# Hybrid attention/Fourier encoder layer on one core: order of the attention blocks, of three waits, and of two projection groups

**Profile.** How to read it: one execution, slowest core, us unless ns; L and a number is a source line. 1 busy time by engine, 2 the same in 40 slices (tenths; PEclk the granted TensorE clock), 3 DMA queues, 4 the chain that set the end, 5 groups by cost and what they waited for, 6 DMA issues and landing times.

```text
span 974.2 us, 12198 instructions
## 1 busy us (share of the span) xinstructions
PE 951.8 (98%) x4442; PEld 790.5 (81%) x4442; DVE 791.9 (81%) x1159; ACT 489.2 (50%) x740; POOL 277.6 (29%) x261
## 2 busy tenths in 40 slices
PE   7999998999999999999999999999999999999996
PEld 6888887787888788888888888888888878888885
DVE  6675587895796799888888897898978779997698
ACT  6575576897303664455445445544555565333200
POOL 2400326775860000001101100100000199790032
PEclk9999999999999999999999999999999999999998
DMA  9335144808231224555563654655526895564212
GB/s 315 93 67 173 28 126 154 278 1 232 114 131 44 87 68 108 133 145 119 119 172 95 143 144 105 155 137 119 137 81 236 346 353 189 195 233 173 108 66 108
DMA packets 110811, 142.08 MB, mean 146 GB/s; under 512 B 21163, under 2 KB 72319, under 8 KB 110752
## 3 DMA queue, kind: packets, MB, share of 16 engines
q1 hardware_dynamic: 104352, 129.69, 40.0%
q0 software_dynamic: 5184, 9.44, 7.2%
q10 hardware_dynamic: 1216, 2.17, 0.7%
HBM read 112.18 MB, written 47.97 MB: 164 GB/s over the span
## 4 chain that ended last, share of the span: by engine, by line
PE 81%; DVE 7%; ACT 4%; issue 3%; DMA 3%; SPq 1%; POOL 0%; DVEq 0%; ACTq 0%; POOLq 0%
PE ps L793 26%; PE ps L795 26%; PE ps L794 26%; DMA db_raw<-in_w_down 2%; ACT prob L2092 1%; DVE prob L1507 1%; DVE bn L1289 1%; DVE acc L1854 1%; DVE pTl L1286 1%; ACT pTh L1904 1%; PE ps L1142 1%; PE ps L828 1%; DVE db_lo L1286 1%; DMA acc<-in_x_prompt 0%; SPq L598 0%
## 5 line engine op out<-in xcount | busy, mean ns | idle before, releaser
L793 PE MATMUL ps<-db_hi,ga_hi 128*128 128x512 f32 x252 | 98.2, 390 | 0.5 <-DVE db_lo L1286 0.5
L795 PE MATMUL ps<-db_hi,ga_lo 128*128 128x512 f32 x252 | 98.1, 389 | 0.0
L794 PE MATMUL ps<-db_lo,ga_hi 128*128 128x512 f32 x252 | 98.1, 389 | 0.0
L793 PE MATMUL ps<-x1h,wa_hi 128*128 128x512 f32 x192 | 75.6, 394 | 0.0
L2214 ACT ACTIVATE hc<-U,taps 128x512 f32<-128x512 f32 x60 | 48.7, 813 | 53.5 <-DVE U L1689 41.4
L795 PE MATMUL ps<-x1h,w_lo 128*128 128x512 f32 x192 | 74.8, 389 | 0.0
L794 PE MATMUL ps<-x1l,wa_hi 128*128 128x512 f32 x192 | 74.7, 389 | 0.0
L1904 ACT ACTIVATE ga_hi<-ga_raw 128x1536 fp32r<-128x1536 f32 x21 | 31.3, 1491 | 66.0 <-DMA db_raw<-in_w_down 29.5
L2219 ACT ACTIVATE hc<-hc 128x512 f32<-128x512 f32 x44 | 27.9, 633 | 70.8 <-DVE hc L1706 70.8
L738 POOL TENSOR_TENSOR acc<-acc,gain_bc 128x1024 f32<-128x1024 f32 x12 | 37.9, 3158 | 82.7 <-ACT bias_bc L1904 82.7
L1286 DVE TENSOR_TENSOR ga_lo<-ga_raw,ga_hi 128x1536 fp32r<-128x1536 f32 x21 | 48.0, 2284 | 15.4 <-ACT ga_hi L1904 15.4
(11 more groups left out here) (321 smaller groups left out, 2962.3 us busy)
## 6 DMA issues: line engine op xcount, KB each, us to landing
w_raw<-in_w_up SPq DMA_DIRECT2D x44, 512.0 KB, 4.8
ga_raw<-gs_scratch SPq DMA_DIRECT2D x21, 768.0 KB, 4.7
ts_scratch<-in_w_down SPq DMA_DIRECT2D x12, 768.0 KB, 15.2
gs_scratch<-gsum SPq DMA_DIRECT2D x9, 1024.0 KB, 4.6
db_raw<-ts_scratch SPq DMA_DIRECT2D x12, 768.0 KB, 6.0
db_raw<-in_w_down SPq DMA_DIRECT2D x9, 768.0 KB, 7.7
ts_scratch<-in_w_down POOLq DMA_DIRECT2D x18, 256.0 KB, 5.0
gs_scratch<-gated SPq DMA_DIRECT2D x9, 512.0 KB
```

The costliest lines, as they stand in the source:

```text
L793: pe.matmul(out, whi, xhi, start=start, stop=False, skip_group_check=onto)
L794: pe.matmul(out, whi, xlo, start=False, stop=False, skip_group_check=onto)
L795: return pe.matmul(out, wlo, xhi, start=False, stop=stop, skip_group_check=onto)
```

**Old kernel.**

- median of 3 runs: 976.9 us (976.08 to 976.94)
- profiled execution: 976.0 us, span 974.2 us, mean granted TensorE clock 0.997
- busy share of the span: PE 98%, PEld 81%, DVE 81%, ACT 50%, POOL 29%
- chain that ended last: PE 81%, DVE 7%, ACT 4%, DMA 3%
- attention, 16 units: about 153 to 234 us from the start

**Computes.**

```python
h = x @ w_in                      # q (8 heads x 64) | k, v (2 kv heads x 64) | f (4 groups x 128)
# windowed attention, per 128-query block i, over the key blocks i-1, i, i+1 that exist:
logits = einsum('bqkgd,bjkd->bkgqj', q_blk, k_blk) * scale + bias      # bias from a shared table
m = maximum(max(logits), sink); p = exp(logits - m)
probs = p / (sum(p) + exp(sink - m))
out = einsum('bkgqj,bjkd->bqkgd', probs, v_blk)
four = fourier_mix(f, w_f)        # DFT over positions and channels, then a linear map
mix = concat(rms_norm(attn), rms_norm(four)) @ w_o
x = layer_norm(ALPHA * x + mix);  x = layer_norm(ALPHA * x + conv_ffn(x))
```

**Modification.** The order of `PAIRS` puts block 3 of the first sequence between the two heavy pairs of the second half, so that units 10, 11 are light and 12, 13 heavy (before: 10, 11 heavy, 12, 13 light). `WO_UNITS` goes from (3, 4, 10, 12) to (4, 5, 10, 11). Ahead of the loop `logits(1, 0)` and `logits(1, 1)` go ahead of `four_low(6)` and `st_low(11)`, and `four_high(7)` goes behind `st_high(11)`; in iteration 1 `proj_high(11)` and `proj_low(11)` go one head earlier. `out_four(0)` and `out_four(1)` go to the end of iterations 14 and 15, behind `weigh_values`, and use banks 5 and 2 (before: 2 and 5), with the waits that belong to them.

```diff
-PAIRS = ((0, 0), (1, 0), (0, 1), (1, 1), (2, 0), (2, 1), (3, 0), (3, 1))
+PAIRS = ((0, 0), (1, 0), (0, 1), (1, 1), (2, 0), (3, 0), (2, 1), (3, 1))
-WO_UNITS = (3, 4, 10, 12)
+WO_UNITS = (4, 5, 10, 11)
 def four_bank(g):
-    return (1, 2, 5)[(g + 1) % 3]
+    return (5, 2)[g] if g < 2 else (1, 2, 5)[(g + 1) % 3]
@@ out_four(g), PE
                 if g == 0:
+                    pe.wait_ge(pt_lo, pt_before(14))
+                elif g == 1:
                     pe.wait_ge(logit_done, 63)
-                elif g == 1:
-                    pe.wait_ge(pt_lo, pt_before(12))
                 elif g == 2:
                     pe.wait_ge(logit_done, 64)
                 else:
-                    pe.wait_ge(w_free, g - 2)
+                    pe.wait_ge(w_free, max(g - 2, 2))
@@ main loop, PE
-                    if n >= UNITS - 2 and j == 1:
-                        out_four(n - UNITS + 2)
                 if n:
                     weigh_values(n - 1)
+                if n >= UNITS - 2:
+                    out_four(n - UNITS + 2)
@@ ahead of the loop, DVE
+            logits(1, 0)
+            logits(1, 1)
             four_low(6)
             st_low(11)
-            logits(1, 0)
-            logits(1, 1)
             four_low(7)
@@ main loop, DVE
-                    if n == 1 and j == 2:
+                    if n == 1 and j == 1:
                         proj_low(11)
@@ ahead of the loop, ACT
                 exp(0, j)
-                if j == 2:
-                    four_high(7)
             st_high(11)
+            four_high(7)
             exp(1, 0)
@@ main loop, ACT
-                    if n == 1 and j == 1:
+                    if n == 1 and j == 0:
                         proj_high(11)
```

**Effect.** New time over old: 1.0043, so close to no change.

The changed kernel takes 980.9 us (median of 5 runs, 978.85 to 981.85); the kernel before, run beside it, 976.1 us (5 runs, 975.45 to 976.94). The ratio is 1.0043, with an interval of 1.0032 to 1.0054: slower, by 4.9 us if the two medians are compared and by 4.2 us (3.1 to 5.3) by the ratio. The median is 0.5 us above the upper end of the range and 1.6 above the forecast. The profiled execution of the changed kernel is the quickest of its five: 978.85 us, span 976.9, 2.7 more than the span before, where the forecast was 2.4 more. So there are two things to explain: 2.7 us in a quick execution, and 1.5 to 2 us more in the middle one.

What follows compares the result with a forecast made beforehand. PE was taken as the bound (busy 98%), the DVE and ACT chain inside the attention; -0.1 at the squares and +2.5 for the stall give +2.4 on 976.0, 978.4, or 979.3 us on the median, range 976.8 to 980.4.

Steps and rivals of the forecast that it cites:

- Part 1: Ahead of the loop, logits moved first end PE's wait at 148.66: net -1.4 us (-1.6 to 0); iteration 1 gives 0.
- The 0.2 us put down for POOL: At unit 0, POOL's delayed last square brings the probabilities about 0.2 us after PE is ready, cutting -1.6 to -1.4.
- Parts 2 and 3: Attention iterations: new pair order and splits, each paid split 0.62 us, four paid in light iterations; together +0.6 us.
- the rival of hidden splits: Light iterations: ACT slack makes all four splits free, -1.9 us in place of +0.6, result about 976.9; chance 0.14.
- Part 4: End of the attention: heavy unit 13 adds three matmuls; squares start at 239.3, gain 0.1 us (-1.9 to +1.0 with part 3).
- Part 5: At out_four(3): bank 2 is freed only by out_add(1), behind four splits on DVE; PE stalls 2.5 us (0 to 2.6).
- the 81% of PEld: Busy share of PE's weight loads, by the skill a sign of room to swallow the stall later.
- the case of 976.8: Later stages paced by ACT, POOL or DMA swallow the stall at out_four(3): 976.8 us; chance 0.09.
- the list of waits: PE's waits: 6.7 us in the attention, one of 0.5 us behind it, so a stall there is paid in full.
- the clock falls in the stall: At out_four(3): the stall halves the clock, twelve matmuls take 2.7 us more, 982.0 us; chance 0.07.
- The chances of faster, same and slower: Whole kernel against a bound of 0.2% or 1.95 us: faster 0.06, same 0.26, slower 0.68.
- the list ahead of them: Chances by case: forecast 0.62, splits hidden 0.14, swallowed later 0.09, clock 0.07, faster 0.06, unnamed 0.02.

Runs made afterwards that it cites:

- before_head: Kernel before with the three waits alone (the DVE and ACT reordering ahead of the loop and in iteration 1): 974.9 us, ratio 0.9984.
- after: The changed kernel, whole change against the kernel before: 980.9 us, ratio 1.0043; run once more 980.95 us, ratio 1.0036.
- before_free_splits: Kernel before with WO_UNITS = (2, 6, 8, 10), splits only in heavy iterations without a take-out: 975.8 us, ratio 0.9991.
- the adds first: Changed kernel with the splits wo_low(3, *) moved behind out_add(1) on DVE, new banks kept: 976.85 us, ratio 0.9996.
- before_new_banks: Kernel before with only the bank swap of out_four(0) and out_four(1) and its waits: 980.8 us, ratio 1.0034.
- the filled kernel: Changed kernel with ten unused matmuls ahead of out_four(3) on PE: 979.4 us, ratio 1.0024; again 979.3 us, ratio 1.0027.

**Why the prediction was right, and where it was not.**

**Part 1, the three waits: right.** -1.4 forecast; -1.6 at the squares of `before_head`, -1.6 in after while the first blocks run. The 0.2 us put down for POOL was not due.

**Parts 2 and 3, the pairs and the splits: right, to hundredths.** DVE of after, the starts of units 4, 5, 6 and then 10, 11, 12:

```profile
174.36 0.69 DVE L1286 TENSOR_TENSOR pTl<-ps,pTh 128x512 fp32r<-128x512 f32 x1 [0.20 <-ACT pTh L1904]
...
179.20 0.69 DVE L1286 TENSOR_TENSOR pTl<-ps,pTh 128x512 fp32r<-128x512 f32 x1 [0.33 <-ACT pTh L1904]
...
185.00 0.69 DVE L1286 TENSOR_TENSOR pTl<-ps,pTh 128x512 fp32r<-128x512 f32 x1 [0.33 <-ACT pTh L1904]
...
204.35 0.69 DVE L1286 TENSOR_TENSOR pTl<-ps,pTh 128x512 fp32r<-128x512 f32 x1 [0.21 <-ACT pTh L1904]
...
209.18 0.69 DVE L1286 TENSOR_TENSOR pTl<-ps,pTh 128x512 fp32r<-128x512 f32 x1 [0.33 <-ACT pTh L1904]
...
214.88 0.69 DVE L1286 TENSOR_TENSOR pTl<-ps,pTh 128x512 fp32r<-128x512 f32 x1 [0.23 <-ACT pTh L1904]
```

Iterations 4 and 5 take 4.84 and 5.80 us (forecast 4.84 and 5.82), 10 and 11 take 4.83 and 5.70 (4.84 and 5.71). The others (3, 7, 8, 9, 12) lie within 0.01 us of the forecast too. Unit 13 starts 0.98 us earlier, where 0.75 was forecast, since part 1 gave 1.6 and not 1.4. In iteration 5 the split stands where the forecast put it, between the take-out's square and an exponential that starts as it ends:

```profile
182.69 0.59 ACT L2107 ACTIVATE sqa<-ps 128x512 f32<-128x512 f32 x1
183.16 0.72 ACT L2113 ACTIVATE woh0F<-wor0F,vec 128x512 fp32r<-128x512 f32 x1
183.78 0.61 ACT L2092 ACTIVATE prob<-prob,negm 128x385 f32<-128x385 f32 x1
```

So the rival of hidden splits falls, and `before_free_splits` has its price from the other side.

**Part 4: right.** Gain at the squares 0.1 forecast, 0.2 measured without the fall of the clock near 165. The single parts close: -1.6 (waits) + 0.78 (pairs, splits unmoved) + 0.62 (a fourth paid split) = -0.2.

**Part 5: right.** PE lost 2.5 us between starts, as forecast; `out_four(3)` came 9.79 us after the squares, where 9.74 + 0.06 were reckoned. The banks alone make the loss, and the adds first remove it. Nothing swallowed it: +2.45 at the transposes, +2.38 at the down projection, some 460 us later. So the 81% of PEld, from which the prediction drew the case of 976.8, was no sign of room here, and the list of waits was.

**What failed is the chance of the rival "the clock falls in the stall", and its price.** It was given 0.07, because 1.9 us left the clock alone, and 2.7 us for twelve matmuls at half the rate. With a profile there are three executions with the stall unfilled: after at 978.85 us (no fall), after at 980.95 and `before_new_banks` at 978.7 of span (both with it). Of the ten timed executions of after, three lie between 978.6 and 979.5 and seven between 980.4 and 981.9, and of the five of `before_new_banks` one at 978.5 and four from 980.6 on. That the upper group is the one with the fall was seen in the profiles of two executions only (the middle one of the second five of after, and the profile of `before_new_banks`). The mean granted clock of each timed execution, 0.995 to 0.999 in the lower group of after and 0.994 to 0.997 in the upper, does not part them. But the distance of the groups is what the fall costs, 1.4 to 1.6 us, and up to 2.0 with the one near 165, and of the nineteen timed executions of the filled kernel only one lies above 980.4. So it is in all likelihood the usual case and not the rare one, and the median of after is +4 where a quick execution is +2.7. The price was too high since the clock came back after some 3.4 us, inside the twelve matmuls. With 1.6 in the sum, the profiled base of 976.0 + 2.4 + 1.6 is 980.0, and 980.9 on the scale of the medians, as measured. Part of that agreement is luck, since the kernel before ran at 976.1 beside the change and not at 976.9; as a difference the sum is 4.0 us, where the ratios of the two sets of after give 4.2 and 3.5. The range, which left this case out, should have held it.

The chances of faster, same and slower do not quite add up: by the list ahead of them same is 0.28 (0.05 + 0.14 + 0.09) and slower 0.66, not 0.26 and 0.68.

TensorE: Matmul & The Clock Gate (the Trainium skill), HAM oscillation, ties the fall to waits of PE longer than the ones in question. The records differ: a wait of 2.35 us was enough in two of three. The same page, What's actually happening, says of the point at which the clock comes up that it differs from run to run of one kernel; for the fall the two executions of after agree, 0.50 in one and 1.00 in the other behind the same waits.

**What to carry to other kernels.**

Before a buffer is given to another user, ask which event frees it and what stands ahead of that event on the engine that gives it: here 2.7 us of work that nobody needed yet, and moving it behind one add was worth all of it. Work woven into another engine's loop is free or paid by what that engine waits for at that point; put it where a longer chain covers it, and expect the next engine (here POOL) to take back part of the gain. And when a change makes a wait of TensorE of some 2 us, price it with and without a fall of the clock, and compare distributions, since one profile shows one of the two.

**What had not been expected of the hardware.**

- One program, one stall of 2.35 us, two outcomes: granted clock 1.00 throughout, or 0.50 for some 3.4 us, at 1.6 us (1.4 in `before_new_banks`, which has the same stall). Ten unused matmuls in the stall kept it at 1.00 in both profiles and brought the median from 980.9 to 979.3 us.
- The clock also fell near 165 us, in seven of the thirteen profiles of changed kernels: in six of the ten with three waits that add up to 1.7 us within 4 us, and in one (`before_free_splits`) of the three with a single wait of 1.8 to 1.9 us. In the kernel before, 1.9 us at the same place left it at 1.00 in its one profile. It costs about 0.4 us behind the three waits and 0.1 in iteration 2 of `before_free_splits` (4.61 us in place of 4.49), and it was in none of the forecast's terms. Whether the kernel before has it in some executions stays open, since each profile shows one.
